# A two-layer encoder trunk on one core: the rows of the split activations at 520 elements instead of 512

## The chip, the core and the metric

The kernel runs on one NeuronCore of a Trainium2 chip. The metric is the device time of one execution in microseconds (us). Everything is float32 in memory. Each large product is made of three products of rounded halves, as told below.

## What is computed

The reference is a trunk of two layers and a last RMSNorm, for one sequence of 256 positions with 2048 channels. Cut to its products:

```python
def hybrid_layer(x, ...):
    hn = rms_norm(x, norm_w)
    u = einsum("bsd,dn->bsn", hn, w_in) + b_in        # 2048 x 20496, ten blocks of 2048 and 16 gates
    q, k, v, o, z_a, gates, glu_a, glu_b, z_b, g_a, g_b = split(u)
    y_a = (mLSTM in both directions of q, k, v, gates; o, norm, z_a) @ w_a
    y_b = (depthwise conv of glu_a * sigmoid(glu_b), width 31; layer norm; z_b) @ w_b
    merged = sigmoid(g_a) * y_a + sigmoid(g_b) * y_b
    return x + merged @ w_out

for l in range(2): x = hybrid_layer(x, ...)
return rms_norm(x, final_norm_w)
```

There are thirteen products of 256 x 2048 by 2048 x 2048 in each layer, and they make up nearly all of the arithmetic.

## The kernel before

**Tiling.** Activations lie turned: channels on the 128 partitions, positions along a row. KT = 16 rows hold the 2048 channels. The weights stream from memory in *column pairs*: 2048 rows by 256 columns, in four chunks of four row tiles (QC = 4, KQ = 4). A layer has 104 column pairs (NP): 16 for the two halves of the GLU, 40 for the four heads of the mLSTM (ten each), 16 for g_A and W_A, 8 for z_B, 16 for g_B and W_B, and 8 for W_out. Both layers have 208.

**Halves.** A float32 operand is split into a rounded high part and a rest, both of type float32r. ScalarE writes the high part of a weight chunk (line 389), VectorE the rest (line 690). They go to W[:, chunk, 0 or 1, row tile, column]. The activations are held in `Hs` (the layer's normed input, later the merged branches) and `YC` (the inputs of W_A and W_B) in the same way. A row of either has 512 elements: 256 high parts, one for each position, and then the 256 rests.

**The matmuls.** `multiply` (lines 1240 to 1258) takes one column pair through the array. For every row tile and each of the two halves of 128 columns it issues one *pair* of matmuls: the long one (line 1256) loads the high part of the weights and streams the whole row of 512 elements of `Hs` or `YC`; the short one (line 1257) loads the rest of the weights and streams the first 256 elements of the same row. So the order on TensorE is long, short, long, short, and every matmul has a weight load of its own. One column pair has 32 pairs of matmuls, the whole kernel 208 x 32 = 6656. `multiply_turned` (lines 1273 and 1275, the two column pairs of v in each head) exchanges the operands: it loads 128 elements of `Hs` as weights and streams rows of W. The gates have 32 more pairs (lines 1333 and 1334), whose weights are in `GS`, a view of the front half of `YC`, cleared once by GpSimd (line 348) and filled before `YC` has its own use.

**Order.** All five engines run programs written out by hand and meet through semaphores. TensorE waits for each weight chunk's rest (lo_made) and, before the first chunk of a column pair, for the PSUM banks (pairs_out); `ps` has two sets of two banks that alternate. ScalarE may overwrite the high half of a chunk when the matmuls on it are done (multiplied). VectorE does the convolution (line 792) between the splits. Between the column pairs of a head TensorE has small plain float32 matmuls (lines 1392 and 1413 among them).

**What the change touches.** The two lines that allocate `Hs` and `YC`, the view `GS`, and GpSimd's clearing of it. All other code takes slices of these names. In address order a partition holds X, `Hs`, `YC`, RAW, W, CP, M, HEAD, QB, EW and the small buffers. `Hs` starts 128 bytes past a multiple of 2048, and so does each of its rows before the change; the 128-column pieces of W start 128 bytes past multiples of 512.

Of the kernel before, what the change touches and what calls it, by code (L numbers as in the profile page):

```python
# [30 lines left out]
F32 = mybir.dt.float32  # L31
F32R = mybir.dt.float32r
# [4 lines left out]
P = 128  # L37
L = 2
D = 2048
S = 256  # L40
ST = S // P
KT = D // P
# [4 lines left out]
DW_TAPS = 31  # L47
PAD = DW_TAPS // 2
CW = S + PAD
EPS = 1e-6  # L50
NG = 4 * H
GATE0 = 5 * D
# [59 lines left out]
def build_trunk(nc, x, norm_w, w_in, b_in, qk_conv_w, mlstm_norm_w, w_a, dw_w, dw_b,  # L112
                ln_w, ln_b, w_b, w_out, final_norm_w, out):
    with ExitStack() as ctx:
        def sb(name, shape, dt=F32):
            return ctx.enter_context(nc.sbuf_tensor(name, shape, dt))

        def sem(name):
            return ctx.enter_context(nc.semaphore(name))


        X = sb("X", [P, KT, S])
        Hs = sb("Hs", [P, KT, 2 * S], F32R)
        YC = sb("YC", [P, KT, 2 * S], F32R)
        RAW = sb("RAW", [P, QC, KQ, PC])
        W = sb("W", [P, QC, 2, KQ, PC], F32R)
        CP = sb("CP", [P, KT * CW + PAD])
        M = sb("M", [P, KT, S])
# [23 lines left out]
        KV_ = K_  # L152
        GW = HEAD[:, 2 * HT, :].rearrange("p (k g) -> p k g", k=KT)

        GS = YC[:, 0:KT // 2, :].rearrange("p k (a g) -> p (k a) g", a=2)
        GLOW, GATES = HEAD[0:NG, 2 * HT + 1, :], HEAD[0:NG, 2 * HT + 2, :]
        F_R, A_R, I_R, G_R, C_R, CB_R, Z_R, N_R = (HEAD[0:2 * H, i, :] for i in range(8))
        RS = EW[0:2 * H, 0:2, :]
# [32 lines left out]
        gs_clear = sem("gs_clear")  # L191
# [66 lines left out]
        def conv_in(tile, tap):  # L258

            return CP[:, ds(tile * CW + tap, S)]  # L260

        def conv_out(tile, count):

            return CP[:, tile * CW:(tile + count) * CW].rearrange(
                "p (t c) -> p t c", c=CW)[:, :, PAD:CW]

# [4 lines left out]
        def buf(g):  # L271

            return (EW, QB)[g % 2]
# [66 lines left out]
        @block.gpsimd  # L340
        def _(pool):
            steps = Steps(pool, pool_steps)
            steps.mark(nc.gpsimd.memset(IDENT[:], 0.0))
            steps.wait()
            nc.gpsimd.affine_select(out=IDENT[:], in_=IDENT[:], compare_op=ALU.not_equal, fill=1.0,
                                    base=0, pattern=[[-1, P]], channel_multiplier=1
                                    ).then_inc(ident_made, 1)
            nc.gpsimd.memset(YC[:, 0:KT // 2, :].bitcast(F32), 0.0).then_inc(gs_clear, 1)
            steps.mark(nc.gpsimd.memset(GC[:], 0.0))
            steps.mark(nc.gpsimd.memset(QPAD[:], 0.0))  # L350
            pool.wait_ge(rows_turned, 1)
            steps.mark(nc.gpsimd.memset(CP[:, 0:KT * CW].rearrange("p (t c) -> p t c", c=CW)
                                        [:, :, 0:PAD], 0.0))
            steps.mark(nc.gpsimd.memset(CP[:, KT * CW:], 0.0))
            steps.wait()
            pool.sem_inc(pads_made, 1)
            with pool.Fori(0, L) as l:

                n0 = pool.snap(l * NP)
                for c in range(QC):  # L360
                    pool.wait_ge(hi_made, n0 * QC + (c + 1))
                    nc.gpsimd.tensor_tensor(out=WL[:, c, :, :], in0=RAW[:, c, :, :],
                                            in1=WH[:, c, :, :].bitcast(F32), op=ALU.subtract
                                            ).then_inc(lo_made, 1)
                with pool.Fori(0, H) as h:
                    u = pool.snap(l * H + h)
                    pool.wait_ge(exp_made, u + 1)
                    pool.sem_inc(heads_seen, 1)
                    for d in range(2):

                        sign = 1 - 2 * d
                        w = EW[:, 2 * d:2 * d + 2, :]
                        nc.gpsimd.affine_select(out=w, in_=w, compare_op=ALU.is_ge, fill=0.0,
                                                base=0, pattern=[[-P * sign, ST], [sign, S]],
                                                channel_multiplier=-sign).then_inc(masked, 1)
                    pool.wait_ge(v_bias_in, u * 16 + 16)
                    pool.wait_ge(pairs_out, l * NP + h * 10 + (AT_HEAD + 8))
                    nc.gpsimd.tensor_tensor(out=VS, in0=VS,
                                            in1=VB.unsqueeze(1).to_broadcast([P, ST, DH]),
                                            op=ALU.add).then_inc(v_made, 1)  # L380
# [3 lines left out]
        def _(act):  # L384
# [63 lines left out]
            with act.Fori(0, L) as l:  # L448
# [8 lines left out]
                act.wait_ge(gs_clear, 1)  # L457
                nc.scalar.copy(GS[:, :, 0:NG], GW).then_inc(gw_hi, 1)

# [39 lines left out]
                with act.Fori(0, H) as h:  # L499
# [46 lines left out]
                    act.wait_ge(ya_made, u + 1)  # L546
                    nc.scalar.copy(YC[:, ds(h * HT, HT), 0:S], KV_).then_inc(ya_hi, 1)  # L547

# [36 lines left out]
                def cb_high(g):  # L585
                    act.wait_ge(cb_made, l * 4 + (g + 1))
                    nc.scalar.copy(YC[:, 4 * g:4 * g + 4, 0:S], buf(g)[:]).then_inc(cb_hi, 1)

# [94 lines left out]
        def _(dve):  # L683
# [19 lines left out]

            v.memset(EPSC[:], EPS)
            v.memset(ONES[:], 1.0).then_inc(ones_made, 1)
# [31 lines left out]
            with dve.Fori(0, L) as l:  # L737
# [21 lines left out]
                for p in range(KT // 2):  # L759
                    if p + 1 < KT // 2:  # L760
# [3 lines left out]
                dve.wait_ge(gw_hi, l + 1)  # L764
                v.tensor_tensor(GS[:, :, P:P + NG], GW, GS[:, :, 0:NG].bitcast(F32), ALU.subtract
                                ).then_inc(gw_lo, 1)
# [114 lines left out]
                with dve.Fori(0, H) as h:  # L881
# [145 lines left out]
                    for t in range(HT):  # L1027
                        if t % 2 == 0:
# [6 lines left out]
                    dve.wait_ge(ya_hi, u + 1)  # L1035
                    v.tensor_tensor(YC[:, ds(h * HT, HT), S:2 * S], KV_,
                                    YC[:, ds(h * HT, HT), 0:S].bitcast(F32), ALU.subtract
                                    ).then_inc(ya_lo, 1)
# [198 lines left out]
        def _(pe):  # L1237
# [85 lines left out]
            with pe.Fori(0, L) as l:  # L1323
# [8 lines left out]
                for k in range(KT):  # L1332
                    mm(px[:, 0, :], GS[:, k, 0:P], Hs[:, k, :], start=(k == 0), stop=False)  # L1333
                    i = mm(px[:, 0, S:2 * S], GS[:, k, P:2 * P], Hs[:, k, 0:S],
                           start=False, stop=(k == KT - 1))
# [156 lines left out]
```

## Time and profile before

| what | value |
|---|---|
| time, median of 3 runs | 2508.16 us (2506.74 to 2509.56) |
| the profiled execution's own time | 2513.03 us |
| its span, from the first to the last instruction | 2511.3 us |
| TensorE busy, share of the span | 99% |
| VectorE busy | 77% |
| ScalarE busy | 52% |
| moved from and to memory | 444.95 MB, 177 GB/s |
| mean granted clock of TensorE | 0.995 of full |

How to read it: the profiled execution is 4.87 us longer than the median of the three runs, and 1.7 us of its time lie outside the span. Matmuls are pipelined and the profile models their ends, so that a matmul's duration (399 ns for 512 columns) overlaps the next one's. What a matmul costs a busy TensorE is the distance from its start to the start of the next. This distance is called its *step* below; the step of a pair is from one long matmul's start to the next long one's.

### The profile page before, as it was taken

Reading aid. Unit: us, or ns where it says so; the run is one execution under the profiler, and the core shown is the slowest. Engines: PE = TensorE matmul, PEld = TensorE weight load, DVE = VectorE, ACT = ScalarE, POOL = GpSimd, SP = SyncE. Lnnn points to the kernel's source line nnn. Section 1 sums busy time; section 2 is a strip of 40 time slices with the busy share of each in tenths; the row PEclk is TensorE's granted clock in tenths of the full one; section 3 lists DMA queues with packets and bytes.
Section 4 is the critical chain, followed back from the end, with each engine's and each line's share of the span. In section 5 each row is a group of like instructions: output and inputs, shape, how many; then the busy total and the mean of one; then the engine's idle time right before and its main releaser. Section 6 shows DMA issues by size and latency. Waiting matters only on the chain.

```text
span 2511.3 us, 43931 instructions
## 1 busy us (share of the span) xinstructions
PE 2476.9 (99%) x14063; PEld 2152.5 (86%) x14063; DVE 1933.7 (77%) x2872; ACT 1317.3 (52%) x1574; POOL 57.9 (2%) x43
## 2 busy tenths in 40 slices
PE   7999999999999999999989999999999999999999
PEld 6888888888888888888878888888888888888887
DVE  5788989888887876556568888888888877765565
ACT  5545454545465557555354454545454555665543
POOL 2000000000000000000010000000000000000000
PEclk9999999999999999999999999999999999999999
DMA  6666656555566666665546665556555666666653
GB/s 185 176 191 181 181 165 182 174 174 168 167 184 184 185 183 185 184 187 181 169 140 182 190 179 173 177 164 183 163 176 163 189 185 186 177 190 185 189 178 131
DMA packets 447922, 444.95 MB, mean 177 GB/s; under 512 B 17968, under 2 KB 445760, under 8 KB 447808
## 3 DMA queue, kind: packets, MB, share of 16 engines
q1 hardware_dynamic: 447808, 443.74, 59.2%
q8 instruction: 34, 0.56, 0.1%
q14 instruction: 80, 0.66, 0.1%
HBM read 441.59 MB, written 2.10 MB: 177 GB/s over the span
## 4 chain that ended last, share of the span: by engine, by line
PE 95%; issue 2%; DVE 2%; ACT 1%; SPq 0%; DVEq 0%; DMA 0%; ACTq 0%
PE ps L1256 55%; PE ps L1257 28%; PE ps L1273 5%; PE ps L1275 2%; PE px L1413 1%; PE px L1392 1%; PE px L1319 1%; DVE Hs L751 0%; DVE HEAD L1030 0%; PE px L1383 0%; SPq L289 0%; PE px L1333 0%; ACT YC L547 0%; ACT W L389 0%; PE px L1400 0%
## 5 line engine op out<-in xcount | busy, mean ns | idle before, releaser
L1256 PE MATMUL ps<-Hs,W 128*128 128x512 f32 x5120 | 1814.1, 399 | 10.2 <-DVE Hs L751 10.2
L1257 PE MATMUL ps<-Hs,W 128*128 128x256 f32 x5120 | 1435.4, 280 | 0.0
L690 DVE TENSOR_TENSOR W<-RAW,W 128x1024 fp32r<-128x1024 f32 x824 | 1015.7, 1239 | 447.3 <-ACT W L389 442.6
L389 ACT CAST W<-RAW 128x1024 fp32r<-128x1024 f32 x832 | 866.6, 1048 | 930.2 <-PE ps L1257 820.4
L1256 PEld LDWEIGHTS ps<-Hs,W 128*128 128x128 f32 x5120 | 963.4, 188 | 247.2 <-DVE Hs L751 12.8
L1257 PEld LDWEIGHTS ps<-Hs,W 128*128 128x128 f32 x5120 | 968.3, 189 | 0.3
L792 DVE SCALAR_TENSOR_TENSOR ACC<-CP,CWT,ACC 128x256 f32<-128x256 f32 x928 | 388.1, 477 | 0.0
L1256 PE MATMUL ps<-YC,W 128*128 128x512 f32 x1024 | 363.3, 399 | 0.0
L1257 PE MATMUL ps<-YC,W 128*128 128x256 f32 x1024 | 287.6, 281 | 0.0
L1256 PEld LDWEIGHTS ps<-YC,W 128*128 128x128 f32 x1024 | 192.4, 188 | 48.1
L1257 PEld LDWEIGHTS ps<-YC,W 128*128 128x128 f32 x1024 | 193.4, 189 | 0.0
L1273 PE MATMUL ps<-W,Hs 128*128 128x512 f32 x512 | 181.6, 399 | 0.0
L1275 PE MATMUL ps<-W,Hs 128*128 128x256 f32 x512 | 143.1, 280 | 0.0
L402 ACT ACTIVATE T<-ps,PAR 128x256 f32<-128x256 f32 x288 | 119.8, 466 | 0.0
L1273 PEld LDWEIGHTS ps<-W,Hs 128*128 128x128 f32 x512 | 96.1, 188 | 22.9
L1275 PEld LDWEIGHTS ps<-W,Hs 128*128 128x128 f32 x512 | 96.5, 189 | 0.2
L697 DVE TENSOR_TENSOR QB<-ps,T 128x512 f32<-128x512 f32 x112 | 76.5, 683 | 1.0 <-ACT T L398 1.0
L906 DVE SCALAR_TENSOR_TENSOR HEAD<-QPAD,PAR,HEAD 128x256 f32<-128x256 f32 x128 | 58.2, 524 | 0.2
L446 ACT ACT_TABLE_LOAD x42 | 53.9, 1283 | 0.8
L906 DVE SCALAR_TENSOR_TENSOR QB<-QPAD,PAR,QB 128x256 f32<-128x256 f32 x128 | 52.8, 479 | 1.4 <-DVE QB L906 1.4
L389 ACT ACT_TABLE_LOAD x38 | 48.8, 1283 | 0.7
L446 ACT ACTIVATE QB<-QB 128x512 f32<-128x512 f32 x48 | 30.3, 632 | 18.5 <-DVE QB L697 18.2
(179 smaller groups left out, 982.2 us busy)
## 6 DMA issues: line engine op xcount, KB each, us to landing
RAW<-in_w_in_dram SPq DMA_DIRECT2D x640, 512.0 KB, 3.7
RAW<-in_w_a_dram SPq DMA_DIRECT2D x64, 512.0 KB, 3.3
RAW<-in_w_b_dram SPq DMA_DIRECT2D x64, 512.0 KB, 3.3
RAW<-in_w_out_dram SPq DMA_DIRECT2D x64, 512.0 KB, 4.1
M<-in_x_dram SPq DMA_DIRECT2D x2, 1024.0 KB, 8.0
HEAD<-in_b_in_dram SPq DMA_DIRECT2D x8, 256.0 KB, 3.7
out_dram<-M SPq DMA_DIRECT2D x4, 512.0 KB, 2.7
CP<-in_dw_w_dram SPq DMA_DIRECT2D x3, 128.0 KB, 4.4
```

Source lines behind the costliest of these rows:

```text
L389: nc.scalar.copy(WH[:, c, :, :], RAW[:, c, :, :]).then_inc(hi_made, 1)
L402: i = nc.scalar.activation(T[:, q, t, :], ps[:, 2 * q + t, S:2 * S], ACT.Identity, bias=bias(t))
L446: nc.scalar.activation(where, where, ACT.Sigmoid).then_inc(done, 1)
L690: v.tensor_tensor(WL[:, c, :, :], RAW[:, c, :, :], WH[:, c, :, :].bitcast(F32), ALU.subtract).then_inc(lo_made, 1)
L697: v.tensor_tensor(dst, ps[:, 2 * q:2 * q + 2, 0:S], T[:, q, :, :], ALU.add).then_inc(pairs_out, 1)
L792: steps.mark(v.scalar_tensor_tensor(out=dst, in0=src, scalar=w, in1=ACC[:, t, :], op0=ALU.mult, op1=ALU.add))
L906: ins = v.scalar_tensor_tensor(out=dst[:, t, :], in0=src, scalar=w, in1=dst[:, t, :], op0=ALU.mult, op1=ALU.add)
L1256: mm(bank, WH[:, c, kk, cols], act_in[:, kt, :], start=(kt == 0), stop=False)
L1257: i = mm(bank[:, S:2 * S], WL[:, c, kk, cols], act_in[:, kt, 0:S], start=False, stop=(kt == KT - 1))
L1273: mm(bank, Hs[:, kt, s * P:(s + 1) * P], W[:, c, :, kk, :], start=(kt == 0), stop=False)
L1275: i = mm(bank[:, 1, :], Hs[:, kt, S + s * P:S + (s + 1) * P], W[:, c, 0, kk, :], start=False, stop=(kt == KT - 1))
L1319: i = mm(px[:, bank, at + s * P:at + (s + 1) * P], columns[:, s:s + 1].to_broadcast([P, P]), IDENT[:], start=True, stop=True)
```

## The change

The rows of `Hs` and `YC` get eight unused elements (32 bytes) at their end: 520 elements, 2080 bytes, from one row's start to the next instead of 512 elements, 2048 bytes. The program sees the first 512 of each. The order of the matmuls stays long, short, long, short.

```diff
 CW = S + PAD
+ROW_PAD = 8
 EPS = 1e-6
...
         X = sb("X", [P, KT, S])
-        Hs = sb("Hs", [P, KT, 2 * S], F32R)
-        YC = sb("YC", [P, KT, 2 * S], F32R)
+        Hs = sb("Hs", [P, KT, 2 * S + ROW_PAD], F32R)[:, :, 0:2 * S]
+        YC = sb("YC", [P, KT, 2 * S + ROW_PAD], F32R)[:, :, 0:2 * S]
...
-        GS = YC[:, 0:KT // 2, :].rearrange("p k (a g) -> p (k a) g", a=2)
+        GS = YC[:, :, 0:S]
...
-            nc.gpsimd.memset(YC[:, 0:KT // 2, :].bitcast(F32), 0.0).then_inc(gs_clear, 1)
+            nc.gpsimd.memset(GS.bitcast(F32), 0.0).then_inc(gs_clear, 1)
```

`GS` was 16 tiles of 256 elements packed in the first eight rows of `YC`; it is now the first 256 elements of each of the 16 rows, since eight padded rows can't be read as 16 evenly spaced tiles. GpSimd clears as many elements as before (4096), in 16 pieces instead of one. `YC` moves up by 512 bytes and everything behind it, the weights included, by 1024. The 128-column pieces of W still start 128 bytes past multiples of 512, and row kt of `Hs` now starts 128 + 32 * kt bytes past a multiple of 2048. No engine gets an instruction more or less, and none changes its place: apart from the shape of GpSimd's clearing, the order of instructions of all five engines is word for word the same.

## Rows read from the trace of the kernel before

**Rows 1.** The page's first two parts: busy time by engine, TensorE in 40 slices.
```profile
PE 2476.9 (99%) x14063; PEld 2152.5 (86%) x14063; DVE 1933.7 (77%) x2872; ACT 1317.3 (52%) x1574; POOL 57.9 (2%) x43
...
PE   7999999999999999999989999999999999999999
```

**Rows 2.** The page's fourth part: the chain that ended last, by engine.
```profile
PE 95%; issue 2%; DVE 2%; ACT 1%; SPq 0%; DVEq 0%; DMA 0%; ACTq 0%
```

**Rows 3.** Waits over the span: engine, line, waited for: us, times, longest us.
```profile
ACT W L389 <- PE ps L1257: 820.4, 536, 6.5
...
DVE W L690 <- ACT W L389: 442.6, 366, 6.0
```

**Rows 4.** Engines by stretch: us, busy of PE, PEld, DVE, ACT, POOL, PEclk, DMA share, GB/s.
```profile
22.56:23.84 1.28, 1.28 (x6) 1.09 (x6) 1.28 (x1) 1.28 (x2) 1.28 (x1) 0.50 0.92 312
...
100.00:200.00 100.00, 100.00 (x578) 87.47 (x578) 88.21 (x146) 47.29 (x60) 0.00 (x0) 1.00 0.67 191
800.00:900.00 100.00, 100.00 (x568) 86.67 (x567) 79.90 (x119) 54.22 (x60) 0.00 (x0) 1.00 0.60 182
1340.00:1440.00 100.00, 100.00 (x568) 86.76 (x567) 86.86 (x143) 46.51 (x59) 0.00 (x0) 1.00 0.65 185
2000.00:2100.00 100.00, 100.00 (x567) 86.76 (x567) 79.03 (x123) 56.35 (x62) 0.00 (x0) 1.00 0.60 184
```

**Rows 5.** Timeline of TensorE at half clock: start us, duration us, instruction.
```profile
22.56 0.63 PE L1256 MATMUL ps<-Hs,W 128*128 128x512 f32 x1
...
23.84 0.63 PE L1256 MATMUL ps<-Hs,W 128*128 128x512 f32 x1
```

**Rows 6.** Timeline of TensorE, first layer, column pairs of the GLU.
```profile
230.15 0.40 PE L1256 MATMUL ps<-Hs,W 128*128 128x512 f32 x1
230.38 0.28 PE L1257 MATMUL ps<-Hs,W 128*128 128x256 f32 x1
230.50 0.39 PE L1256 MATMUL ps<-Hs,W 128*128 128x512 f32 x1
230.73 0.27 PE L1257 MATMUL ps<-Hs,W 128*128 128x256 f32 x1
230.84 0.40 PE L1256 MATMUL ps<-Hs,W 128*128 128x512 f32 x1
```

**Rows 7.** The same, second layer, the same column pairs' code.
```profile
1400.18 0.40 PE L1256 MATMUL ps<-Hs,W 128*128 128x512 f32 x1
...
1401.24 0.40 PE L1256 MATMUL ps<-Hs,W 128*128 128x512 f32 x1
```

**Rows 8.** Timeline of TensorE where `multiply_turned` ends in a head's float32 matmuls.
```profile
272.10 0.39 PE L1273 MATMUL ps<-W,Hs 128*128 128x512 f32 x1
...
272.80 3.61 PE L1392 MATMUL px<-QB,HEAD 128*128 128x256 f32 x16
```

**Rows 9.** Timeline of TensorE around a wait for the first layer's input.
```profile
30.69 0.40 PE L1256 MATMUL ps<-Hs,W 128*128 128x512 f32 x1
...
31.75 0.40 PE L1256 MATMUL ps<-Hs,W 128*128 128x512 f32 x1
...
33.34 0.50 PE L1256 MATMUL ps<-Hs,W 128*128 128x512 f32 x1 [1.07 <-DVE Hs L751]
...
33.80 0.40 PE L1256 MATMUL ps<-Hs,W 128*128 128x512 f32 x1
...
34.49 0.40 PE L1256 MATMUL ps<-Hs,W 128*128 128x512 f32 x1
```

**Rows 10.** Timeline of GpSimd in the first 17 us: the clearing and its neighbours.
```profile
1.49 3.51 POOL L348 MEMSET YC<- 128x4096 f32 x1
4.93 0.15 POOL L349 MEMSET GC<- 128x64 f32 x1
5.02 0.53 POOL L350 MEMSET QPAD<- 128x520 f32 x1
16.11 0.31 POOL L352 MEMSET CP<- 128x240 f32 x1 [10.55 <-PE ps L1295]
```

**Rows 11.** Timeline of ScalarE: the first copy into `GS`.
```profile
34.63 0.40 ACT L458 CAST YC<-HEAD 128x256 fp32r<-128x256 f32 x1
```

## The prediction

> **What bounds the kernel now.** I read the busy shares first. TensorE is busy for 99% of the span and in every slice but the first at 80% or more [rows 1]. The chain that ended last is TensorE for 95% [rows 2]. The longest waits are those of the others: ScalarE waits 820.4 us for the matmuls that free its weight chunk, and VectorE waits 442.6 us for ScalarE [rows 3]. So nothing feeds TensorE late, and the time is the number of matmul pairs times the step of a pair. The question for this change is whether the step depends on where a row starts.
>
> The steps come from the timeline. In the first layer's GLU two pairs take 230.84 - 230.15 = 0.69 us, about 346 ns each [rows 6]. In the second layer the same code takes 1401.24 - 1400.18 = 1.06 us for three pairs, about 353 ns each [rows 7]. The stretches of 100 us say the same with more digits. There are 578 matmuls in 100 us in the first case, so 346 ns for a pair; 567 or 568 in the others, so 352 to 353 ns [rows 4]. I write 346.7 and 353.3 ns from here (1.06 us over three, and a difference of two per cent between the counts). I call them the short gait and the long gait.
>
> What would the columns alone cost? A pair streams 512 + 256 = 768 columns, 320 ns at 2.4 GHz. While the granted clock was 0.50, which is 1.2 GHz, two pairs took 23.84 - 22.56 = 1.28 us, exactly 768 columns each at that clock [rows 4, 5]. So at half clock nothing is lost, and at full clock 27 ns of a pair in the short gait and 33 ns in the long one. This loss is all that a layout of rows could give back: 6656 pairs times 27 to 33 ns, some 200 us.
>
> **How often each gait occurs.** The 48 column pairs behind the heads walk in the long gait in both layers (the stretches at 800 and 2000 us) [rows 4]: 2 x 48 x 32 = 3072 pairs. The GLU's 512 pairs have the short gait in the first layer and, by my reading of the timeline, the long one in the second from 1320 us on, about 400 of 512. The heads' 2560 pairs have both, changing after the small matmuls; I take half each. That is 3072 + 400 + 1280 = 4752 long and 1904 short, a mean of 351.4 ns, and 6656 x 351.4 ns = 2339 us of the span.
>
> **The change part by part.** *Streaming a padded row.* 6144 of the 6656 pairs stream a row of `Hs` or `YC` through both matmuls; the row's start moves by 32 bytes from row to row. The cost is not in the trace, where every row starts at the same place within 2048 bytes. Three rows bear on it. First, `multiply_turned` streams W, whose row of 512 is two pieces of 256 that lie 4096 bytes apart, and loads its weights from `Hs`; its two pairs take 272.80 - 272.10 = 0.70 us, the short gait unchanged [rows 8]. Second, both gaits occur with the same code and the same addresses, in layer one and layer two [rows 6, 7], and even within one column pair: 1.06 us for three pairs up to 31.75, then a wait of 1.07 us, then 34.49 - 33.80 = 0.69 us for two [rows 9]. So what selects the gait is the moment at which the stream restarts, not the addresses. Third, the gait is the same whether VectorE is busy for 80 or 87% and DMA for 60 or 65% [rows 4]; no other engine's traffic shows in the step. All three speak for a step that doesn't know the row's start, but none of them has an operand that starts elsewhere than 128 bytes past a multiple of 512. The bounds are therefore wide: from below nothing (the loss of 27 to 33 ns goes in part, see the rivals) to a cost of one or two gait differences of 6.7 ns in half of the pairs. I take zero, because exchanging which operand is streamed moved nothing.
>
> *Loading weights from padded rows.* The 512 turned pairs load 128 elements from `Hs`, each still contiguous. The gait in rows 8 is that of rows 6 although the loads come from different buffers: zero. If it cost one gait difference, 512 x 6.7 ns = 3.4 us.
>
> *Writing and reading the rows on other engines.* VectorE and ScalarE write two or four rows at a time, in pieces of 256 elements that were already 512 apart; the pieces stay, the distance changes. Zero, and hidden behind TensorE except for the first column pair of each layer, where 16 pieces' worth of work leads.
>
> *GpSimd's clearing.* It took 3.51 us as one piece and ended near 5.0 us; what GpSimd does next of weight starts at 16.11 us, after 10.55 us of waiting, and ScalarE first needs the cleared buffer at 34.63 us [rows 10, 11]. Even at three times its duration it would end before 13 us. Zero.
>
> *`GS` and the moved buffers.* The 32 pairs of the gates load weights 2080 bytes apart instead of 1024: zero, or 0.2 us at one gait difference. The buffers behind `YC` move by 1024 bytes and keep their place within 512.
>
> The sum: 2513.03 us + 0 for the profiled execution. The median of the runs lies 4.87 us lower, so **2508.2 us**.
>
> **A rule against the change.** The rows show 27 to 33 ns lost in each pair, with a weight load running beside every matmul. The Trainium skill, "SBUF — State Buffer", section "Who interferes with whom", says that TensorE has two independent read ports, one for the streamed operand and one for weights, and never waits for another engine; the same page counts in lines of 16 bytes, of which 2080 bytes are a whole number. By that rule padding has nothing to remove and nothing to break, and the sum is 2508. By the other reading, that the loss is a clash of these two reads at equal addresses, it would be the 2352 us of the second rival. The trace so far agrees with the rule in that no other engine's traffic moves the step; what makes the loss at full clock it leaves open.
>
> **The rivals.**
> *A, no effect*: as above, 2508 us, 2503 to 2513.
> *B, the long gait disappears.* The long gait holds for some 1500 pairs on end when every row begins at the same place. A start that moves by 32 bytes with each row could keep the stream from falling into it. For: the two gaits are both stable over hundreds of pairs, so something regular holds them, and the regular thing in the code is the spacing. Against: restarts choose between them without any change of address. Price: 4752 x 6.67 ns = 31.7 us, so 2476.5 us if all of it goes, 2492 if half does.
> *C, the loss itself goes.* The eight plain float32 matmuls of 256 columns in a head appear as 16 instructions with a step of (3.61 - 0.38) / 15 = 215 ns, one duration taken off [rows 8]. That is twice the 106.7 ns of 256 columns: I read it as two passes, each element read at half the rate, with a weight load beside each and only 2 ns lost. If a padded row let the long matmul come down to that, with a short one at its smallest step of 0.11 us [rows 6], a pair would take about 328 ns: 6656 x (351.4 - 328) = 156 us, 2352 us. VectorE would rise from 88 to 93% in the GLU [rows 4], which it can bear. Against: the turned pairs.
> *D, unaligned rows cost.* If the stream is fetched in blocks larger than 32 bytes, every second row straddles one more block. One gait difference in half of the pairs is 3328 x 6.67 = 22 us, 2530 us; with both matmuls of a pair, or in all pairs, 44 us, 2552 us. This is the rival on the slower side. It decides from the point at which a block is 64 bytes or more. For: the difference between the gaits, 6.67 ns, is just 16 columns, 64 bytes. Against: the turned pairs, whose streamed row breaks in the middle at no cost (but at an aligned place).
> *E, the long gait everywhere.* The moving start perturbs the short gait as often as the long one; if the long one is what a perturbed stream falls into, the 1904 short pairs cost 12.7 us, 2521 us.
> *F, the change doesn't do what it says.* The allocator could have rounded rows anyway; the addresses given above exclude it, and the time would be 2508 too.
>
> **How the numbers follow.** About 0.2%, 5 us, is what a measurement of this kernel can tell from no change. Chances: A 0.34, F 0.03, B 0.24, C 0.10, D 0.17, E 0.12. Faster is B and C, 0.34; the same is A and F, 0.37; slower is D and E, 0.29. The forecast is A's time. The range goes from 2474 (B in full) to 2533 (E and the cheaper half of D). It leaves out C and the dearer half of D, 0.18. A's own range is 2503 to 2513.
>
> **What would show it.** In the profile of the changed kernel I look at the count of matmuls in 100 us at 800 and at 2000 us. By A it is 567 or 568 there, as before, with some 578 in the first GLU. By B it is 577 or more in all stretches. By C it is above 600, and VectorE's share rises to 93%. By D it is below 563, or rows with odd kt show a longer step than those with even kt. By E it is 567 in the first GLU too. The clearing should end before 13 us, and the first wait of TensorE for `Hs` (1.07 us at 33.34) should stay. The prediction is wrong if the step of a pair depends on the start of a row; it would be wrong by accident if the restarts in the heads fell otherwise and a whole stretch of 550 us changed its gait, which is 1550 x 6.67 ns = 10 us either way.

## The result, and the profile after

| | before | changed |
|---|---|---|
| median | 2506.74 us, 11 runs | 2501.78 us, 11 runs |
| lowest to highest | 2503.75 to 2516.47 us | 2500.11 to 2503.26 us |
| profiled execution, its span | 2513.03 us, 2511.3 us | 2502.47 us, 2500.7 us |

The ratio is 0.9974, with a 95% interval from 0.9962 to 0.9986. So the padded rows are faster by a quarter of a per cent, and the interval does not reach 1. The scatter is a result too: the kernel before spans 12.7 us in its runs, the changed one 3.2 us.

The page of the changed kernel, its busy times and two groups of matmuls (its lines have numbers one higher):

```profile
PE 2468.0 (99%) x14063; PEld 2158.4 (86%) x14063; DVE 1935.3 (77%) x2872; ACT 1316.7 (53%) x1574; POOL 55.6 (2%) x43
...
L1257 PE MATMUL ps<-Hs,W 128*128 128x512 f32 x5120 | 1806.0, 396 | 9.8 <-DVE Hs L752 9.7
...
L1257 PE MATMUL ps<-YC,W 128*128 128x512 f32 x1024 | 359.3, 394 | 0.0
```

The same instructions, the same shares, TensorE still busy for 99% of the span: it is the matmuls themselves that went faster. The stretches of 100 us show how (us, busy of PE, PEld, DVE, ACT, POOL, PEclk, DMA share, GB/s), against [rows 4]:

```profile
100.00:200.00 100.00, 100.00 (x574) 87.63 (x573) 87.68 (x146) 47.10 (x59) 0.00 (x0) 1.00 0.65 187
800.00:900.00 100.00, 100.00 (x574) 87.64 (x573) 79.99 (x120) 55.51 (x61) 0.00 (x0) 1.00 0.61 184
1340.00:1440.00 100.00, 100.00 (x574) 87.62 (x573) 87.68 (x144) 46.42 (x60) 0.00 (x0) 1.00 0.66 190
2000.00:2100.00 100.00, 100.00 (x573) 87.62 (x573) 79.34 (x122) 57.62 (x64) 0.00 (x0) 1.00 0.61 184
```

Before, a stretch had 578 matmuls or 567 to 568. Now all four have 573 or 574. Both gaits are gone, the short one and the long one, and one mean step between them holds in all four. Averaged from start to start over the pairs of such a stretch it is 349.6 ns. (Below, a step with a decimal is always such an average, over the pairs of a stretch behind the heads; the counts stand beside it. A count of 100 us includes the matmuls cut by its two ends.)

It is a mean, not a gait. The timeline of TensorE in the changed kernel, one column pair on `Hs` (start us, duration us; only long matmuls shown):

```profile
1002.83 0.40 PE L1257 MATMUL ps<-Hs,W 128*128 128x512 f32 x1
1003.18 0.39 PE L1257 MATMUL ps<-Hs,W 128*128 128x512 f32 x1
...
1004.24 0.39 PE L1257 MATMUL ps<-Hs,W 128*128 128x512 f32 x1
1004.58 0.39 PE L1257 MATMUL ps<-Hs,W 128*128 128x512 f32 x1
1004.92 0.40 PE L1257 MATMUL ps<-Hs,W 128*128 128x512 f32 x1
...
1008.06 0.40 PE L1257 MATMUL ps<-Hs,W 128*128 128x512 f32 x1
1008.42 0.40 PE L1257 MATMUL ps<-Hs,W 128*128 128x512 f32 x1
1008.78 0.39 PE L1257 MATMUL ps<-Hs,W 128*128 128x512 f32 x1
...
1014.01 0.40 PE L1257 MATMUL ps<-YC,W 128*128 128x512 f32 x1
```

The step changes with the row tile (kt, one of the 16 rows of 128 channels): 0.34 us at 1004.24 and 1004.58 (row tile 2), 0.36 us at 1008.06 and 1008.42, where row tile 7 ends and 8 begins. The first 16 pairs take 1008.42 - 1002.83 = 5.59 us and the next 16 take 5.59 us again. The pattern repeats after eight row tiles, and 8 x 32 bytes are 256 bytes. Averaged over more than 60 column pairs behind the heads, the sixteen steps of the first eight row tiles and those of the second eight agree to 0.2 ns. They are, in ns, 359, 349, 354, 347, 347, 343, 352, 353, 348, 348, 345, 352, 347, 347, 345, 361 (two for each of the eight row tiles). So the step goes with the place where a row starts, and repeats after 256 bytes. Whether it is the row's own place that counts, the experiments tell.

The turned column pairs, which load their weights from the padded rows of `Hs`, got slower. One step stands out, at row tile 5 of the first of them:

```profile
266.89 0.42 PE L1274 MATMUL ps<-W,Hs 128*128 128x512 f32 x1
267.28 0.39 PE L1274 MATMUL ps<-W,Hs 128*128 128x512 f32 x1
```

It takes 388 ns, and the step eight row tiles later does so again. Without the wait at the start of each second one, the turned column pairs have a mean step of 353.7 ns, against 350.4 before.

Two small edits did what was foreseen. GpSimd's clearing takes as long in 16 pieces as in one, and TensorE's wait for the first layer's input stayed, against 1.07 us in [rows 9]:

```profile
1.48 3.51 POOL L349 MEMSET YC<- 128x4096 f32 x1
...
33.28 0.50 PE L1257 MATMUL ps<-Hs,W 128*128 128x512 f32 x1 [1.10 <-DVE Hs L752]
```

### The profile page after: what moved, and what is told of

The parts are those of the page before. It is cut to its first block, busy times and chain, and to the rows that moved or that the text cites. A ratio compares the mean times of both kernels' runs of the same rounds, so it can differ in the third digit from the quotient of the medians.

```text
span 2500.7 us, 43931 instructions
## 1 busy us (share of the span) xinstructions
PE 2468.0 (99%) x14063; PEld 2158.4 (86%) x14063; DVE 1935.3 (77%) x2872; ACT 1316.7 (53%) x1574; POOL 55.6 (2%) x43
## 4 chain that ended last, share of the span: by engine, by line
PE 95%; issue 2%; DVE 2%; ACT 1%; DVEq 0%; DMA 0%; ACTq 0%
PE ps L1257 55%; PE ps L1258 28%; PE ps L1274 5%; PE ps L1276 2%; PE px L1414 1%; PE px L1393 1%; PE px L1320 1%; DVE Hs L752 0%; DVE HEAD L1031 0%; PE px L1384 0%; PE px L1334 0%; DMA M<-in_x_dram 0%; ACT W L390 0%; ACT YC L548 0%; PE px L1401 0%
```

## Experiments

Theory 1: the step depends on the *distance*, modulo 256 bytes, between the place from which a load reads its weights and the place at which the streamed row starts. In the kernel before it is 0 for every pair; in the changed one it runs through all eight multiples of 32 bytes. Theory 2: only the unequal spacing from row to row matters, since it throws the stream out of its gaits. Theory 3: the row's own place counts. Theory 4: the weights' own place counts.

### A constant distance instead of padded rows

The kernel before, with unused bytes between YC and RAW; 8 elements are 32 bytes:

```diff
+        GAP = sb("GAP", [P, 8])        # 8, 16, 24, 32, 40, 48, 56 or 64 elements
         RAW = sb("RAW", [P, QC, KQ, PC])
```

> Rows stay 512 elements apart; 32 unused bytes between YC and RAW move the weights (and all behind them) by 32 bytes against the rows, the same distance for every row. Theory 1 (distance): the step of a pair depends on the distance, modulo 256 bytes, between the place from which the weights are loaded and the place at which the streamed row starts. Then one new step holds in every stretch, and the count of matmuls in 100 us at 800, 1340 and 2000 us is neither 567 nor 578 in all three; the time moves by up to 30 us either way. Theory 2 (spacing): what matters is that the next row starts at another place within 256 bytes than the last. Then this kernel walks as the kernel before: 567 or 568 matmuls in 100 us behind the heads, about 2507 us. Theory 3 (absolute start of a row): as theory 2, since the rows themselves did not move.

> As the run with 32 bytes, with 64. Theory 1: again another constant step, different from that at 0 and 32 bytes. Theories 2 and 3: 567 or 568 matmuls in 100 us behind the heads, about 2507 us.

> As the run with 32 bytes, with 128. Theory 1: another constant step, or that of the kernel before if the distance counts modulo 128 or less. Theories 2 and 3: 567 or 568 matmuls in 100 us behind the heads, about 2507 us.

The unused bytes move RAW and every buffer behind it too, not the weights alone; the turned column pairs and the run with 240 bytes, both below, tell these apart. One execution each took 2517.87, 2524.79 and 2509.98 us. The stretches at 800 and 2000 us, first with 32 bytes:

```profile
800.00:900.00 100.00, 100.00 (x568) 86.84 (x567) 79.19 (x123) 54.84 (x61) 0.00 (x0) 1.00 0.61 187
2000.00:2100.00 100.00, 100.00 (x569) 86.84 (x568) 79.02 (x121) 55.86 (x62) 0.00 (x0) 1.00 0.60 186
```

With 64 bytes, the stretch in the first GLU, which before had the short gait with 578 matmuls:

```profile
100.00:200.00 100.00, 100.00 (x568) 86.89 (x567) 87.69 (x145) 45.51 (x57) 0.00 (x0) 1.00 0.64 187
```

With 128 bytes:

```profile
100.00:200.00 100.00, 100.00 (x572) 87.65 (x571) 87.45 (x146) 46.31 (x59) 0.00 (x0) 1.00 0.65 186
800.00:900.00 100.00, 100.00 (x571) 87.68 (x570) 79.75 (x120) 54.80 (x61) 0.00 (x0) 1.00 0.62 188
```

At 128 bytes there is one step of 351.1 ns, which the kernel before never has. No row of `Hs` or `YC` moved, so theory 3 falls, and all rows are equally spaced, so theory 2 can't be all. At 64 bytes the step is 353.3 ns in all stretches, in the heads too: the short gait was not seen there, and this is the slowest kernel of the series but one. Its mean is that of the long gait, where another mean was expected. At 32 bytes the count alone would not have told theory 1 from the others (568 is the old count, a miss of what I expected of this run); but the steps now alternate between 360.9 and 345.8 ns, a rhythm of two pairs, where [rows 7] has one of three. And a second step exists at 32 bytes as well. In the first head the same run has the short one:

```profile
234.91 0.39 PE L1257 MATMUL ps<-Hs,W 128*128 128x512 f32 x1
...
245.31 0.39 PE L1257 MATMUL ps<-Hs,W 128*128 128x512 f32 x1
```

These are 10.40 us over 30 steps, 346.7 ns each.

> The changed kernel with rows 528 elements apart (64 bytes of padding instead of 32). Theory 1: the distances 0, 64, 128, 192 bytes follow each other, and the steps repeat every 4 row tiles instead of every 8. Theory 2: likewise a pattern over 4 row tiles, with an average near 349.6 ns. Theory 3: if a block is 64 bytes, every row is now aligned and the step is that of the kernel before, 346.7 or 353.3 ns.

Rows of 528 elements, one execution: 2505.34 us.

```diff
-ROW_PAD = 8
+ROW_PAD = 16
```

```profile
800.00:900.00 100.00, 100.00 (x574) 87.71 (x573) 79.96 (x121) 55.52 (x61) 0.00 (x0) 1.00 0.62 185
1340.00:1440.00 100.00, 100.00 (x569) 87.52 (x568) 86.96 (x143) 46.24 (x59) 0.00 (x0) 1.00 0.65 187
```

The pattern over four row tiles is there, with a mean of 350.0 ns, and it can differ from stretch to stretch (569 in the second layer's GLU). Blocks of 64 bytes, the mechanism of rival D, are out: with every row a multiple of 64 bytes from the last the step did not go back to either gait behind the heads.

### Distance or the weights' own place; modulo what

> 128 unused bytes in front of Hs, so Hs, YC and the weights all move by 128 bytes and keep their distance to each other; rows 512 elements apart. Theory 1 (the distance between the loaded weights and the streamed row counts): as the kernel before, 567 or 568 matmuls in 100 us behind the heads, two gaits of 346.7 and 353.3 ns. Theory 4 (the weights' own address counts, not the distance): the single step of 351.1 ns of the run with 128 bytes between YC and RAW, 571 or 572 matmuls in 100 us in every stretch.

```diff
         X = sb("X", [P, KT, S])
+        GAP = sb("GAP", [P, 32])
         Hs = sb("Hs", [P, KT, 2 * S], F32R)
```

```profile
800.00:900.00 100.00, 100.00 (x568) 86.71 (x567) 79.17 (x119) 54.51 (x60) 0.00 (x0) 1.00 0.62 186
1340.00:1440.00 100.00, 100.00 (x579) 87.48 (x578) 88.20 (x146) 46.75 (x60) 0.00 (x0) 1.00 0.66 189
2000.00:2100.00 100.00, 100.00 (x579) 88.18 (x578) 80.21 (x124) 58.22 (x65) 0.00 (x0) 1.00 0.62 189
```

The two old gaits (568 and 579) and not the 351.1 ns: theory 4 falls. The distance counts. And behind the heads of the second layer, at 2000 us, this run had the *short* gait, which the profiled run before had not (2503.00 us here).

> 256 unused bytes between YC and RAW. If the distance counts modulo 256 bytes, as the repetition after eight padded rows says: as the kernel before, 567 or 568 behind the heads and both gaits of 346.7 and 353.3 ns. If it counts modulo 512 or more: another constant step, as with 32, 64 and 128 bytes.

```profile
800.00:900.00 100.00, 100.00 (x579) 88.19 (x578) 80.43 (x121) 55.60 (x61) 0.00 (x0) 1.00 0.61 184
1340.00:1440.00 100.00, 100.00 (x568) 86.76 (x567) 86.92 (x143) 46.70 (x59) 0.00 (x0) 1.00 0.65 187
```

Again both gaits at their old steps, 346.7 and 353.3 ns: 256 bytes are as good as none (2506.90 us). The gait now changed places, short behind the first layer's heads and long in the second GLU.

### The other distances

> 192 unused bytes between YC and RAW. Theory 1: a constant step of its own in each stretch between 342 and 354 ns; an ordering by distance isn't foreseen. 0, 32, 64 and 128 bytes gave 353.3 (or 346.7), 353.3, 353.3 and 351.1 ns behind the heads. If it is below 346.7 ns in all stretches, the time is under 2480 us.

> 224 unused bytes between YC and RAW. Theory 1: a constant step of its own in each stretch between 342 and 354 ns. Nothing in the trace says which.

> 96 unused bytes between YC and RAW. Theory 1: one step or two of its own between 342 and 354 ns in the long stretches; the turned pairs of the run with 160 bytes, where load and stream change places, should show the same.

> 160 unused bytes between YC and RAW. Theory 1: one step or two of its own between 342 and 354 ns, and its turned pairs those of the plain pairs with 96 bytes: with the operands exchanged, the distance d becomes 256 - d. With 32 bytes the turned pairs took 347.0 ns and with 224 bytes the plain ones 346.7; with 64 and 192, 353.3 and 353.3.

The steps of all eight distances behind the heads, with the counts in 100 us from 800 us on:

```
distance   step ns          matmuls in 100 us   one execution, us
0          346.7 or 353.3   568 (before)        2513.03
32         353.3            568                 2517.87
64         353.3            568                 2524.79
96         346.7            578                 2488.11
128        351.1            571                 2509.98
160        350.0            573                 2502.71
192        353.3            568                 2517.76
224        346.7            578                 2484.21
```

The rows behind it, of the run with 192 bytes, the one with 224, the one with 96, and the one with 160:

```profile
800.00:900.00 100.00, 100.00 (x568) 87.14 (x568) 79.19 (x123) 54.65 (x61) 0.00 (x0) 1.00 0.62 188
```
```profile
800.00:900.00 100.00, 100.00 (x578) 88.63 (x577) 80.51 (x121) 54.66 (x62) 0.00 (x0) 1.00 0.62 183
2000.00:2100.00 100.00, 100.00 (x579) 88.65 (x578) 80.37 (x126) 56.83 (x63) 0.00 (x0) 1.00 0.62 189
```
```profile
800.00:900.00 100.00, 100.00 (x578) 88.05 (x577) 81.17 (x121) 55.93 (x62) 0.00 (x0) 1.00 0.61 182
2000.00:2100.00 100.00, 100.00 (x579) 88.03 (x578) 80.39 (x125) 56.95 (x62) 0.00 (x0) 1.00 0.62 191
```
```profile
800.00:900.00 100.00, 100.00 (x573) 87.15 (x573) 79.91 (x121) 55.51 (x61) 0.00 (x0) 1.00 0.61 185
```

At 96 and 224 bytes the short step holds for the plain pairs (those of `multiply`) through all stretches, without a second gait. At 192 bytes, where a new step was expected, the mean behind the heads is again 353.3 ns; in parts of the heads, from 1477 us on for one, it is 348.9 ns. No distance gave a constant step below 346.7 ns.

The turned column pairs test the same thing with load and stream exchanged: at a distance d of the plain pairs theirs is 256 - d. In the timeline, the first and the 32nd long matmul of a turned column pair, with 32 bytes and then with 224:

```profile
266.11 0.40 PE L1274 MATMUL ps<-W,Hs 128*128 128x512 f32 x1
...
276.87 0.39 PE L1274 MATMUL ps<-W,Hs 128*128 128x512 f32 x1
```
```profile
262.02 0.40 PE L1274 MATMUL ps<-W,Hs 128*128 128x512 f32 x1
...
272.97 0.39 PE L1274 MATMUL ps<-W,Hs 128*128 128x512 f32 x1
```

10.76 us over 31 steps are 347.1 ns where the plain pairs have 353.3, and 10.95 us are 353.2 ns where the plain pairs have 346.7. The two kinds of pair have exchanged their steps, as the distances did. In the runs with 96 and 160 bytes it is the same way round: behind their first steps the turned column pairs run at 350.0 and 346.7 ns, just what the plain pairs have at 160 and 96. With 224 bytes there is one thing more: only the first turned column pair of a head has the 353.3 ns. The second, which follows the head's small matmuls, runs at 346.7 ns. So at a distance of 32 bytes, too, both steps occur, and they change over where the stream restarts.

### Is it the spacing after all?

> The changed kernel (rows 520 elements apart) with the weights laid out so that they follow: in W the high and the rest of a row tile lie side by side and each row tile starts 2080 bytes behind the last, so the weights of row tile kt start 32 * kt bytes further, as its row in Hs and YC does. The distance between load and stream is 0 modulo 256 for all row tiles, as in the kernel before, though the spacing is the padded one. Theory 1 (distance): both gaits of the kernel before return, stretches of 346.7 ns (578 in 100 us) and of 353.3 ns (567), with no pattern over eight row tiles. Theory 2 (the spacing itself breaks the gaits): 349.5 ns everywhere, 573 or 574.

```diff
-        W = sb("W", [P, QC, 2, KQ, PC], F32R)
+        W = sb("W", [P, QC, KQ, 2 * PC + ROW_PAD], F32R)[:, :, :, 0:2 * PC]
...
-        WH, WL = W[:, :, 0, :, :], W[:, :, 1, :, :]
+        WH, WL = W[:, :, :, 0:PC], W[:, :, :, PC:2 * PC]
```

```profile
100.00:200.00 100.00, 100.00 (x567) 87.28 (x566) 86.76 (x144) 46.32 (x59) 0.00 (x0) 1.00 0.64 184
800.00:900.00 100.00, 100.00 (x568) 86.66 (x567) 79.26 (x121) 54.60 (x61) 0.00 (x0) 1.00 0.61 186
```

2526.01 us, the slowest of all, with 353.7 ns in every stretch. Theory 2 is out: padded rows do not bring 349.6 ns if the weights follow them. But theory 1 missed as well, for it wanted both gaits back and the short one never came. The timeline of that run, with the weight loads (PEld), shows what the statement left out:

```profile
1400.31 0.39 PE L1257 MATMUL ps<-Hs,W 128*128 128x512 f32 x1
1400.32 0.19 PEld L1258 LDWEIGHTS ps<-Hs,W 128*128 128x128 f32 x1
1400.55 0.28 PE L1258 MATMUL ps<-Hs,W 128*128 128x256 f32 x1
1400.55 0.19 PEld L1257 LDWEIGHTS ps<-Hs,W 128*128 128x128 f32 x1
```

A load starts with the matmul *before* the one that it serves. So the load for row tile kt + 1 runs beside the last matmul of row tile kt, and one load in four sees a distance of 32 bytes, not 0. The distance that counts would be that of a load to the stream beside it. That this accounts for the 353.7 ns was not tried; the loads of the constant distances are not touched by it, since there every row tile has the same place.

> The changed kernel with 64 more bytes between YC and RAW: every distance between load and stream grows by 64 bytes. As the padded rows pass through all eight distances of 32 bytes anyway, theory 1 (distance) says that the same sequence of steps comes two row tiles later, with the same mean of 349.6 ns, 573 or 574 matmuls in 100 us in every stretch: the pair with 360.9 ns moves from row tile 7 to 9, that is 1. Theory 3 (the row's own place modulo 256): the sequence stays where it was. For the kernel with rows 512 apart the same 64 bytes moved the mean step from a mix of 346.7 and 353.3 to 353.3 ns.

The padded kernel with `GAP` of 16 elements, 2501.14 us, the same column pair as above:

```profile
1002.78 0.39 PE L1258 MATMUL ps<-Hs,W 128*128 128x512 f32 x1
...
1003.82 0.40 PE L1258 MATMUL ps<-Hs,W 128*128 128x512 f32 x1
1004.18 0.40 PE L1258 MATMUL ps<-Hs,W 128*128 128x512 f32 x1
1004.54 0.39 PE L1258 MATMUL ps<-Hs,W 128*128 128x512 f32 x1
```

The two steps of 0.36 us, at 1008.06 and 1008.42 in the changed kernel (row tile 7 and 8), are now at 1003.82 and 1004.18 (row tile 1 and 2). All sixteen steps are the old ones to within 0.2 ns, two row tiles later, and the mean is 349.6 ns again. The 64 bytes that cost the unpadded kernel its short gait cost the padded one nothing, because it passes through all distances anyway.

> Only Hs gets the padding, YC keeps rows 512 elements apart. Theory 1: the column pairs on Hs show the pattern over eight row tiles with a mean near 349.6 ns; those on YC have one distance (0) for all rows and fall within a few pairs into one of its two gaits, without a pattern, at 346.7 or 353.3 ns. If the padding of either buffer did something else (its neighbours' place, the clearing), both kinds of column pair would show the same step.

```diff
-        YC = sb("YC", [P, KT, 2 * S + ROW_PAD], F32R)[:, :, 0:2 * S]
+        YC = sb("YC", [P, KT, 2 * S], F32R)
```

2499.84 us. Where a column pair on `YC` follows one on `Hs`:

```profile
1013.24 0.40 PE L1257 MATMUL ps<-YC,W 128*128 128x512 f32 x1
1013.60 0.39 PE L1257 MATMUL ps<-YC,W 128*128 128x512 f32 x1
1013.95 0.39 PE L1257 MATMUL ps<-YC,W 128*128 128x512 f32 x1
...
1024.00 0.39 PE L1257 MATMUL ps<-YC,W 128*128 128x512 f32 x1
```

After two pairs of 0.36 and 0.35 us the stream on `YC` is in the short gait: 1024.00 - 1013.95 = 10.05 us for 29 pairs, 346.6 ns. The column pairs on `Hs` keep the pattern. All 32 column pairs on `YC` behind a padded one did this, none fell into the long gait. My reading, which no run tests by itself: coming from the padded pattern the stream always enters at the same moment, and at distance 0 the moment of entry selects the gait.

### How fine the distance counts

> Rows 512 apart; the weights are moved by 240 bytes inside their buffer (RAW stays). Is the pattern of distances finer than 32 bytes? If blocks of 32 bytes or more count, this is the step at 224 bytes (346.7 ns everywhere, 578) or at 0 (both gaits). If 16 bytes count, another step, down to some 342 ns, which single pairs of the changed kernel had.

```profile
100.00:200.00 100.00, 100.00 (x579) 88.02 (x578) 88.21 (x146) 47.17 (x59) 0.00 (x0) 1.00 0.66 191
800.00:900.00 100.00, 100.00 (x567) 87.41 (x566) 79.90 (x119) 54.20 (x60) 0.00 (x0) 1.00 0.60 181
```

2507.68 us, with steps of 346.7 and 353.3 ns: two gaits as at 0, not the single one of the plain pairs at 224. By the means alone it could be distance 0. But in its long gait a short matmul follows its long one after 232 ns and the next long one comes after 122 ns, where the long gait at 0 has 236 and 117. So 16 bytes count too; the hoped-for 342 ns did not appear. RAW stayed where it was here and the buffers behind W moved by 256 bytes, so of all places only the weights' differs modulo 256 from the kernel before.

### The better version, timed

> The kernel with rows 512 apart and 224 bytes between YC and RAW once more, timed. Theory 1: 346.7 ns in every stretch of every execution, since at this distance no other gait was seen: 2484 us within 1 us in all rounds, against a kernel before that scatters between 2495 and 2516 with the gaits it happens to fall into; a ratio of 0.991. If its 346.7 ns was luck, its times scatter like those of before.

Rows 512 apart, 224 bytes between YC and RAW: median 2485.48 us in 6 runs (2481.91 to 2487.66), against 2509.41 us of the kernel before beside it. The ratio is 0.9895, with an interval from 0.9873 to 0.9917. In the profiled execution the step of the plain pairs was 346.7 ns again in every long stretch. The times scatter by 5.8 us, more than the 1 us that I expected. They go with the mean granted clock of the execution: 0.995 for 2481.91 us, 0.992 for 2487.66 us (0.003 of 2485 us would be 7.5 us, an estimate). The 11 runs of before beside it fall into two heaps, six from 2505.30 to 2509.41 us and five from 2515.57 to 2517.64. Their means are 9.6 us apart, with a granted clock of 0.993 to 0.996 in either heap, so here the clock does not tell them apart. It is about what one stretch of 1550 pairs behind the heads is worth in the other gait (1550 x 6.67 ns = 10.3 us).

## Why the prediction was right or wrong

**What bounds the kernel: held.** TensorE's chain, and in it the step of a pair, made the whole difference. Over the whole kernel the plain pairs went from a mean of 351.6 to 349.5 ns, 6144 x 2.1 = 12.9 us won, and the turned ones from 350.4 to 353.7 ns, 512 x 3.3 = 1.7 us lost. That leaves 11.2 us; the spans differ by 10.6 us. No other engine got near.

**The count of gaits: held.** I put 4752 pairs into the long gait and a mean of 351.4 ns; the trace's mean is 351.5. (The lines of [rows 6], at 230 us, lie in the first head, not in the GLU; that the first GLU has the short gait shows in [rows 4].) What the prediction did not see is that this mix is drawn anew in each execution. Its profiled run had the long gait behind both layers' heads; the runs with 128 bytes in front and with 256 bytes between, whose distance is the same modulo 256, had it behind one of the two only.

**Streaming a padded row costs zero: wrong.** This is the step that failed, "I take zero, because exchanging which operand is streamed moved nothing". Exchanging the operands at distance 0 leaves distance 0. The turned pairs in [rows 8] could not tell, and the prediction said itself that no row had an operand elsewhere, but then weighed such rows as evidence against B, C and D. The row itself was over-read as well: 0.70 us for two pairs lies between the gaits (0.69 and 0.71), and over the sixteen turned column pairs of that trace both gaits occur. The measured term is -2.1 ns in the mean of a plain pair, made of -3.7 for pairs from the long gait and +2.9 for those from the short one. The second argument, that the moment of a restart selects the gait and not the addresses, is half of it. The restart selects among the steps that a distance allows: two were seen at 0, 32 and 192 bytes. Which steps these are, the distance sets, and at 64, 96, 128 and 160 bytes only one was seen.

**Loading weights from padded rows costs zero: wrong too,** and smaller. The turned pairs lost 3.3 ns each, 1.7 us, half of what one gait difference would have been by the prediction (3.4 us).

**The forecast.** I gave 2508.2 us and no change; it is 2501.78, inside the range of 2474 to 2533, 0.26% below before, and outside A's own 2503 to 2513. By direction the likeliest case was wrong. And the count of 573 or 574 matmuls in 100 us is none of the signs that the prediction listed. That the time lies so near the forecast is a balance of pairs that won and pairs that lost, which it did not foresee.

**The rivals.** B was the nearest: the long gait does disappear. But its price took the short gait to remain, and both go. With 17.6 us won on 4752 pairs (3.7 ns each) and 5.5 us lost on 1904 (2.9 ns each), 12 us are left of its 31.7. What B describes exists, at another change: at the distance of 224 bytes no plain pair keeps the long gait and the time is 2485 us, where B's estimate was 2476.5. C, the loss of 27 ns itself, stayed in every run: nothing constant below 346.7 ns was found. D's direction is real for single distances (64 and 192 bytes are slower than the mix of before), but its mechanism, blocks of 64 bytes, is not: when the weights moved by 64 bytes and the padded rows stayed, the sequence of steps moved with the weights. E's 353.3 ns in all stretches is what the constant distance of 64 bytes does.

**The rule against the change.** The rows show a step that hangs on where two operands of TensorE lie to each other. The Trainium skill, "SBUF — State Buffer", section "Who interferes with whom", has TensorE's two read ports independent of each other. In this kernel, at full clock and with float32r operands, the measurement decides against that reading: 346.7 to 353.3 ns for the same instructions, by nothing but the distance and, at some distances, the restart. That no other engine delays TensorE still agrees: the steps are the same with VectorE at 80 and at 88%. That the load's reads and the stream's reads collide in SBUF is my explanation of the distance; it was not shown, as no run took the loads away.

**The other small terms: held.** The clearing took 3.51 us as before, the wait at the first input stayed at 1.10 us, and the other engines' means did not move.

## What to carry to other kernels

Where TensorE is saturated with float32r matmuls, each with a weight load of its own, the place of the streamed rows relative to the weights, modulo 256 bytes, can matter; here it was worth a per cent. Try the eight offsets by a dummy buffer between the two allocations before touching a layout: padding rows averages over all offsets, while a fixed good one (here 96 or 224 bytes) keeps the best. Look at the pairs with exchanged operands too, since for them the offset is the other way round. And when an argument of the form "these rows show that X doesn't matter" is made, ask first whether X differs between those rows at all.

## What the runs showed that I had not expected

- At a distance of 0 bytes the same code has two stable steps, 346.7 and 353.3 ns, and holds either over some 1500 pairs. Which one is decided where the stream restarts. Much of the scatter of this kernel's times, 2494.87 to 2519.82 us over all the runs beside the experiments, can be understood so, and the changed kernel, whose pattern is the same in each of its stretches, is steadier (3.2 us in 11 runs). What scatter it has goes with the granted clock: 2500.11 and 2500.52 us at 0.996, 2501.94 to 2503.26 us at 0.994. Two steps were seen at 32 bytes (353.3 and 346.7 ns) and at 192 bytes (353.3 and 348.9 ns) as well.
- The step repeats over 256 bytes of distance and can differ from one multiple of 32 bytes to the next: 353.3, 353.3, 346.7, 351.1, 350.0, 353.3, 346.7 ns at 32 to 224 bytes behind the heads, with no order that I can name.
- At half the granted clock none of this is there: two pairs took 1.28 us before [rows 5], exactly their columns. The pairs at half clock in the runs with 64 and 128 bytes took 640 ns each as well.
